# The ring that the weights land in begins 128 bytes later in each partition

**Profile.** How to read it: one execution, slowest core, us unless ns; L and a number is a source line. 1 busy time by engine, 2 the same in 40 slices (tenths; PEclk the granted TensorE clock), 3 DMA queues, 4 the chain that set the end, 5 groups by cost and what they waited for, 6 DMA issues and landing times.

```text
span 3033.3 us, 52456 instructions
## 1 busy us (share of the span) xinstructions
PE 2932.8 (97%) x21816; PEld 2647.2 (87%) x21816; DVE 1921.8 (63%) x2599; ACT 1531.8 (51%) x2132; POOL 216.4 (7%) x333
## 2 busy tenths in 40 slices
PE   8999999888899999999999999999999999999998
PEld 7899998767688887777999999999989989898997
DVE  6565555864777877887759954445665545555455
ACT  6455454454566666665543357754344434344444
POOL 1011001200000000000076400000000000000000
PEclk9999999988999999999999999999999999999999
DMA  6233233223688887886444444445555555555554
GB/s 237 95 110 115 103 112 112 93 105 118 236 325 320 331 326 294 317 324 236 157 166 166 151 165 169 165 178 216 183 192 195 184 193 191 191 186 194 188 187 153
DMA packets 81954, 582.43 MB, mean 192 GB/s; under 512 B 9024, under 2 KB 9280, under 8 KB 12480
## 3 DMA queue, kind: packets, MB, share of 16 engines
q1 hardware_dynamic: 79056, 566.45, 51.1%
q10 hardware_dynamic: 2672, 12.71, 1.1%
HBM read 574.93 MB, written 4.19 MB: 191 GB/s over the span
## 4 chain that ended last, share of the span: by engine, by line
PE 86%; DVE 9%; ACT 2%; issue 1%; DMA 0%; ACTq 0%; SPq 0%; DVEq 0%
PE PG L822 10%; PE PG L825 10%; PE PG L824 10%; PE PG L849 6%; PE PG L850 6%; PE PG L848 6%; PE PG L880 4%; PE PG L1267 4%; PE PG L1268 4%; PE PG L1269 4%; PE PG L881 3%; PE PG L882 3%; DVE ring_r L724 3%; PE PX L967 2%; PE PX L1320 1%
## 5 line engine op out<-in xcount | busy, mean ns | idle before, releaser
L724 DVE TENSOR_TENSOR ring_r<-ring,work_r 128x1024 fp32r<-128x1024 f32 x492 | 583.3, 1228 | 309.0 <-ACT work_r L717 307.7
L717 ACT ACTIVATE work_r<-ring 128x1024 fp32r<-128x1024 f32 x492 | 493.0, 1051 | 530.7 <-PE PG L825 291.1
L717 ACT ACTIVATE C_r<-ring 128x1024 fp32r<-128x1024 f32 x268 | 269.1, 1052 | 415.6 <-PE PG L825 298.1
L825 PE MATMUL PG<-YT_r,ring_r 128*128 128x256 f32 x1664 | 465.3, 280 | 0.0
L724 DVE TENSOR_TENSOR ring_r<-ring,C_r 128x1024 fp32r<-128x1024 f32 x268 | 319.3, 1233 | 210.7 <-ACT C_r L717 209.5
L825 PE MATMUL PG<-work_r,ring_r 128*128 128x256 f32 x1344 | 375.0, 279 | 0.0
L825 PEld LDWEIGHTS PG<-YT_r,ring_r 128*128 128x128 f32 x1664 | 313.0, 188 | 0.0
L882 PE MATMUL PG<-HT_r,ring_r 128*128 128x256 f32 x960 | 270.5, 282 | 0.0
L825 PEld LDWEIGHTS PG<-work_r,ring_r 128*128 128x128 f32 x1344 | 252.4, 188 | 0.0
L822 PE MATMUL PG<-YT_r,C_r 128*128 128x256 f32 x832 | 235.7, 283 | 7.1 <-DVE ring_r L724 7.1
L822 PE MATMUL PG<-YT_r,work_r 128*128 128x256 f32 x832 | 234.5, 282 | 6.2 <-DVE ring_r L724 6.2
(11 more groups left out here) (660 smaller groups left out, 7244.9 us busy)
## 6 DMA issues: line engine op xcount, KB each, us to landing
ring<-weights SPq DMA_DIRECT2D x472, 1024.0 KB, 4.8
C<-weights SPq DMA_DIRECT2D x32, 1024.0 KB, 4.8
work<-weights SPq DMA_DIRECT2D x32, 1024.0 KB, 5.0
work<-xT SPq DMA_DIRECT2D x4, 512.0 KB, 7.1
XT<-x ACTq DMA_DIRECT2D x1, 2048.0 KB, 10.1
residual<-XT ACTq DMA_DIRECT2D x4, 512.0 KB, 3.0
XT<-residual ACTq DMA_DIRECT2D x1, 2048.0 KB, 11.5
result<-YT SPq DMA_DIRECT2D x8, 256.0 KB, 2.7
```

The lines of the kernel that those rows point to most:

```text
L717: act.activation(w_high(u)[:, c], weights(u)[:, c], ACT.Copy).then_inc(w_hi, 1)
L724: dve.tensor_tensor(w_low(u)[:, c], weights(u)[:, c], w_high(u)[:, c].bitcast(F32), ALU.subtract).then_inc(w_lo, 1)
L825: last = pe.matmul(o, wl, high[:, k, :], start=False, stop=(n == kts - 1), skip_group_check=True)
```

**Old kernel.**

| what | value |
|---|---|
| time, three runs | 3034.84, 3035.41, 3022.68 us; median 3034.84 |
| span of the profiled execution | 3033.3 us |
| PE busy | 2932.8 us, 97% of the span, 21816 matmuls |
| PEld, DVE, ACT, POOL busy | 2647.2, 1921.8, 1531.8, 216.4 us |
| chain that ended last | PE 86%, DVE 9%, ACT 2%, issue 1% of the span |
| of it, DVE writing low parts (L724) | 3% |
| narrow products (256 columns) with the low parts in the ring | L825: 1664 + 1344, mean 280 and 279 ns; L882: 960, mean 282 ns |
| wide products (512 columns) with them, MLP | L849: 512, mean 389 ns |
| DMA | 582.43 MB, mean 192 GB/s |

**Computes.**

```python
proj = h @ w_in[l]                                   # 2048 x 7k, both blocks
x = x + jnp.concatenate([y_dsa, y_rwkv], -1) @ w_out[l]
for e in range(N_EXPERTS):
    he = jax.nn.silu(t @ w_e_gate[e]) * (t @ w_e_up[e])
    y = y + combine[:, e:e + 1] * (he @ w_e_down[e])
...
x = x + merged @ w_out[l]
x = x + jnp.square(jax.nn.relu(h2 @ w_mlp_in[l])) @ w_mlp_out[l]
```

**Modification.** The unnamed gap ahead of the ring grows from 56 to 88 floats (by 128 bytes in each partition), and the gap between the ring and `HT` shrinks from 208 to 176. So the ring's four slots begin at rest 320, and every other tensor stays where it was. `hidden_high`, which is placed by the ring's end and `GAPS[0]`, stays too. The transfers into the ring, ACT's reads, DVE's reads and writes of it and PE's reads of the low parts go to the new addresses; no instruction, wait or order differs.

```diff
@@ -336,9 +336,9 @@
         HALVED = sb("HALVED", [P, 16])
         ONEMU = sb("ONEMU", [P, 27])
         ONEKA = sb("ONEKA", [P, 8])
-        sb("gap", [P, 56])
-
-        GAPS = (208, 0, 0, 48, 0, 128)
+        sb("gap", [P, 88])
+
+        GAPS = (176, 0, 0, 48, 0, 128)
```

**Predicted.** The prediction took PE to bound the kernel (97% busy, 86% of the chain of waits). It summed 3034.8 + 0 (DVE) + 0 (PE), less a little, to 3032 us, range 3006 to 3058 for 8 times in 10.

**After the run.** Run time stayed within half a per cent, up by 0.27%.

The changed kernel takes 3040.65 us (median of 16 executions, 3032.92 to 3047.49) against 3033.97 us (median of 16, 3022.68 to 3037.16): ratio 1.0027, interval 1.0018 to 1.0037. It is slower by about 7 us.

What follows compares the result with a forecast made beforehand.

Steps and rivals of the forecast that it cites:

- DVE doesn't depend on the distance: DVE's writing of the low parts: 1222 against 1218 ns at two distances, 3% of the chain, put at 0.
- No extra work: Whole kernel: the change adds and removes no work, only moves low parts and the weights' landing place by 128 bytes.
- PE's term: PE's products taking a low part: distance matters about 1% at most, 3 ns x 5,376 = 16 us, sign unknown; put at 0.
- the stated range: Time of the changed kernel: 3006 to 3058 us, for 8 times in 10.
- A little taken off: Whole time: lowered from 3034.8 to 3032 us, since one of three runs before was at 3022.7.
- the three cases: Whole time: faster by over 0.5% 0.30, within 0.5% 0.41, slower by over 0.5% 0.29.
- The way to slower: PE's reads of stationary and moving operands meet: 5,376 low-part products x 4 ns = 22 us, so 3056 us; no separate chance.

**Why the time came out as it did, and where the prediction failed.**

The main cause: PE's step from one matmul to the next depends on how the operands that it reads together lie to one another, and moving the ring, and the low parts of the weights with it, by 128 bytes changed that step in most stages, and not always in one direction. Three runs show it. With all tensors moved together by 128 bytes the time stayed at 3033.7 us. With the ring left at its old place and only the low parts of the MLP at the new distance the kernel took 3044.7 us, 11 us more than before. With the ring at its new place and only the MLP's low parts back at the old distance, the kernel took 3039.7 us, and in both of its traces the MLP took its old time to 0.01 us. In the MLP the wide trios (the three products of one piece of weights, 512 columns each) went from 680.3 to 693.4 ns and the narrow ones (256 columns) from 353.4 to 356.6. The MLP has 512 wide and 1,024 narrow trios: 512 x 13.1 ns + 1,024 x 3.2 ns = 10.0 us, and 10.0 us were measured between the MLP's beginning and the end when only its low parts were moved. In the changed kernel's trace these trios take the same time, to 0.1 ns, whether DVE works during them or not, so it is the reading of the low parts and not DVE's writing of them.

The changed kernel loses 9.9 us in the MLP in both of its traces, and 3.2 us in 420 us of the experts, where a trio that takes its low part from the ring goes from a median of 687 to 696 ns while one whose low part lies in `C`, which hasn't moved, keeps its median of 687 (its mean rises by 2 ns, from a cause that no run separates). Against that stands a gain in the second block's projections which comes only in some executions: narrow trios of 353 ns became either 340 ns (10.7 us gained from 1800 to 2240 us, in an execution with a span of 3040.6 us) or 357 ns (2.5 us lost, span 3052.7 us, on another chip). The 340 ns aren't an effect of the new distance alone, as they occur at the old one too. So the median of 3040.65 us is a sure loss of more than 13 us and an unsure gain.

Point by point:

- **DVE doesn't depend on the distance, 0 us.** Right: medians of 1222 and 1218 ns before, 1223 and 1219 after.
- **No extra work, and nothing else on the path.** Right. All instructions stayed in order, and in the MLP the 9.9 us are steps of PE alone. With the low parts of the MLP put back to the old distance, and the transfers and ACT's and DVE's reads left at the new place, the MLP took its old time to 0.01 us. The Trainium skill, "SBUF — State Buffer", section "Terms", says that DMA and engines reach SBUF through separate ports and can't conflict; this run agrees, as far as the place of the ring goes.
- **PE's term put at nothing, with 3 ns x 5,376 products = 16 us as a bound of unknown sign.** This is the step that failed. It took the two wide steps of before, 227 and 230 ns, as two points that bound what distance can do, though they differ in features and in transfers as well, and it had no row for the new distance. It also took 1% for the largest spread that the trace holds. But in the first block of the same trace narrow trios take 340 ns where the high part lies at address 320 modulo 512 bytes, and 354 where it lies at 0, a spread of 4%. Measured per trio, thus per product with a low part: +13.1 ns wide in the MLP, +9 in the experts, +3.2 narrow in the MLP, and -13 or +3.4 in the second block's projections. The terms are up to four times the assumed 3 ns; that they partly cancel, and that the time so lay in the stated range, is luck.
- **A little taken off, to 3032 us.** Wrong in sign: one fast execution among three was read as a hint on the centre. The time rose by 0.27%, 1.0027 with an interval of 1.0018 to 1.0037. That it would stay within 0.5% was the likeliest of the three cases as stated, but for the wrong reason, small terms instead of larger ones that partly cancel.
- **The way to slower: the new distance makes PE's two reads meet, 4 ns each, 22 us.** The mechanism fits what was measured, but the size was not one number: about 14 us were lost in the MLP, experts and first projections together. That it is a meeting of the stationary and the moving read is argued, not shown; what is shown is that the step changes with the place of one operand and not when all move together. The Trainium skill, "SBUF — State Buffer", section "Who interferes with whom", gives PE two read ports, one for each of the two operands, and calls them independent. The trace differs from what one would conclude from it: with the same engines at work, the same trio takes 680.3 or 693.4 ns by the place of one operand, and the measurement decides. What in the reading the place acts on is not shown.

Open: which pair of distances costs what. No run moved the MLP's hidden features along with the ring, or everything to the rest that the ring has now. The remainder by 512 bytes can't be the whole rule either: in the MLP's slower narrow trios, 360.0 and 353.3 ns in turn, each trio's weights lie 512 bytes behind those of the trio before it and its tokens 1,024 bytes, so every remainder stays the same. Whether that is a longer period of the addresses or a rhythm of two trios isn't shown. Nor is the cause of the fast pace. From 1380 us on the pace of narrow trios changes only where the stream was interrupted, and 340 ns occurs at the old distances too (38 trios with all tensors moved together, 93 with only the MLP's low parts moved), so the new distance alone doesn't explain the gain in the projections. Whether the three of 16 executions of before at 3022.7 to 3025.3 us had the 340 ns as well can't be said, as no trace of one exists.

**What to carry to other kernels.**

In a kernel that PE bounds, with fp32r operands streaming back to back, the placement of SBUF tensors can be worth a per cent of a stage: here 10 us of the MLP's 721. The stages differ: of the same move the MLP and the experts lost, and the second block's output lost nothing. So try a move on the copy that one stage reads, and not on the ring that all stages share. Compare such variants by the starts of identical instructions, stage by stage: the MLP's loss was the same to 0.1 us in all three traces that had it, while whole times of one kernel spread over 15 us. One trace of a variant isn't enough where a stage can take two paces: with the ring moved and the MLP's low parts put back, the traced execution was the fastest of ten and its trace ended 8 us ahead of before's, while the median of the ten was 6 us behind.

**What the runs showed of the hardware that was not expected.**

- The mean granted clock says nothing of these differences: it was 0.986 to 0.987 in spans of 3025.1, 3033.3, 3040.6 and 3052.7 us.
- The step is reproducible to a tenth of a nanosecond in the mean: the MLP's wide trio took 680.3 ns before and with all moved together, and 693.3 to 693.4 ns in the changed kernel's two traces and with only the MLP's low parts moved.
- The single steps in a trio don't tell which operand pays. In the changed kernel's wide trios of the MLP (227.0, 227.0, 226.2 ns before) they are 230.8, 229.6 and 233.0 ns, and the largest rise, 6.7 ns, follows the product of high weights with low features, neither of which had moved. Only the sum of the trio is to be compared.
- The same program at the same addresses ran PE's stream at two paces, 340 and 357 ns a narrow trio, for over 200 us at a time and at a granted clock of 1.00. From 1380 us on, a stream kept its pace until other matmuls or a wait interrupted it.
- At the new distance the MLP's trios alternate: 360.0 and 353.3 ns in turn for the narrow ones, 698.3 and 688.3 for the wide ones, where all were even before (353.4 and 680.3).
